# Mixture of experts: compact token positions ordered by chunk, then expert, and an expert's tokens joined from three pieces

**Trace summary.** One profiled execution on the slowest core, in us unless ns is written; L12 is line 12 of the kernel. 1 busy time (PEld: TensorE's weight loads), 2 busy tenths in 40 slices (PEclk: granted clock), 3 DMA queues, 4 the chain that ended last, 5 costly groups with the idle time before them and its releaser, 6 DMA issues.

```text
span 1181.4 us, 14696 instructions
## 1 busy us (share of the span) xinstructions
PE 1036.7 (88%) x5476; PEld 566.5 (48%) x5477; DVE 367.2 (31%) x777; ACT 239.8 (20%) x462; POOL 115.7 (10%) x185
## 2 busy tenths in 40 slices
PE   5998999888997899997789879996968997999793
PEld 1344554444445565653354445553446654655351
DVE  4523300546646310000001474477270000000018
ACT  1320100102504011110001141892141111011012
POOL 5030600030000020000000230000000001000120
PEclk9999999998998899998889889998989999999987
DMA  9989770456746398999999772221094999999993
GB/s 326 408 245 310 217 234 0 161 180 249 282 145 248 130 339 296 398 396 399 397 394 398 285 250 71 72 72 71 1 351 157 373 397 398 394 363 394 395 402 123
DMA packets 118748, 316.57 MB, mean 268 GB/s; under 512 B 8650, under 2 KB 9835, under 8 KB 112477
## 3 DMA queue, kind: packets, MB, share of 16 engines
q1 hardware_dynamic: 105584, 286.34, 65.2%
q0 software_dynamic: 10336, 27.44, 7.4%
q10 hardware_dynamic: 2764, 1.92, 0.6%
HBM read 300.37 MB, written 15.31 MB: 267 GB/s over the span
## 4 chain that ended last, share of the span: by engine, by line
PE 66%; DMA 11%; DVE 7%; ACT 5%; SPq 5%; issue 3%; DVEq 2%; POOL 0%; ACTq 0%; POOLq 0%
PE ps L523 22%; PE ps L771 18%; PE ps L682 7%; PE ps L803 7%; PE ps L752 6%; DMA W<-in_moe_w_up 6%; DMA mods<-in_ada_w 3%; SPq L332 2%; PE ps L553 2%; SPq L337 2%; PE ps L540 2%; DMA W<-y_rows,row_i 1%; DMA y_rows<-hT 1%; ACT hT L1133 1%; SPq L330 1%
## 5 line engine op out<-in xcount | busy, mean ns | idle before, releaser
L523 PE MATMUL ps<-hT,W 128*128 128x384 f32 (+1 forms) x596 | 199.5, 494 | 3.0 <-ACT hT L1133 3.0
L771 PE MATMUL ps<-W,hT 128*64 128x256 f32 x1280 | 150.2, 396 | 18.9 <-DMA W<-in_moe_w_up 17.9
L523 PEld LDWEIGHTS ps<-hT,W 128*128 128x128 f32 x596 | 113.2, 191 | 88.5 <-issue 11.4
L771 PE MATMUL ps<-W,mods 128*64 128x256 f32 x1152 | 134.6, 394 | 19.6 <-DMA W<-in_moe_w_up 15.8
L1627 DVE TENSOR_TENSOR mods<-mods,ps 128x256 f32<-128x256 f32 x38 | 15.5, 420 | 399.7 <-ACT mods L1190 399.7
L803 PE MATMUL ps<-W,mods 128*64 128x512 f32 x608 | 136.3, 593 | 0.0
L771 PEld LDWEIGHTS ps<-W,hT 128*64 128x64 f32 x1280 | 94.9, 143 | 70.5 <-issue 29.7
L771 PEld LDWEIGHTS ps<-W,mods 128*64 128x64 f32 x1152 | 84.9, 142 | 65.6 <-issue 29.0
L682 PE MATMUL ps<-W,hT 128*128 128x512 f32 x192 | 87.2, 612 | 10.7 <-DVE hT L1872 9.6
L803 PEld LDWEIGHTS ps<-W,mods 128*64 128x64 f32 x608 | 43.0, 137 | 75.5 <-issue 72.0
L752 PE MATMUL ps<-E,h 128*128 128x256 f32 x288 | 70.1, 405 | 9.8 <-DVE E L1556 7.4
(11 more groups left out here) (285 smaller groups left out, 946.5 us busy)
## 6 DMA issues: line engine op xcount, KB each, us to landing
W<-in_moe_w_gate SPq DMA_DIRECT2D x32, 2048.0 KB, 14.2
W<-in_moe_w_up SPq DMA_DIRECT2D x32, 2048.0 KB, 16.2
W<-in_moe_w_down SPq DMA_DIRECT2D x32, 2048.0 KB, 17.4
mods<-in_ada_w SPq DMA_DIRECT2D x30, 1024.0 KB, 5.1
W<-in_ada_w SPq DMA_DIRECT2D x18, 1024.0 KB, 9.9
W<-in_a_in_w SPq DMA_DIRECT2D x6, 2048.0 KB, 13.6
W<-in_c_in_w SPq DMA_DIRECT2D x4, 2048.0 KB, 8.6
y_rows<-hT POOLq DMA_DIRECT2D x44, 128.0 KB, 5.5
```

What stands on the lines that cost most here:

```text
L523: last = nc.tensor.matmul(out, a, b, start=(i == 0), stop=(i == len(pairs) - 1))
L771: last = nc.tensor.matmul(ps[64 * fh:64 * fh + 64, B_GU[r], col:col + 256], tok[:, k // 4, k % 4, :], w[:, k, 256 * fh:256 * fh + 256], st ...
```

**Old kernel.**

- time, median of 3 runs: 1181.83 us (1181.21 to 1183.32)
- profiled execution: its own time / its span: 1182.99 us / 1181.4 us
- TensorE matmul busy: 1036.7 us, 88%
- VectorE busy: 367.2 us, 31%
- ScalarE busy: 239.8 us, 20%
- DMA, mean over the span: 268 GB/s, 316.57 MB
- gather matmuls, L752: 288 records, 70.1 us busy, 405 ns mean
- expert gate and up matmuls, L771: 2432 records, 284.8 us busy
- share of the ending chain: TensorE / DMA / VectorE: 66% / 11% / 7%

**Task.**

```python
def moe(h, router_w, router_b, w_gate, w_up, w_down):
    scores = jax.nn.sigmoid((h @ router_w).astype(jnp.float32))
    ...                                   # top 2 of 16 experts, inside one group of 4
    gates = jnp.sum(jax.nn.one_hot(idx, N_EXPERTS) * w[..., None], axis=-2)
    hid = jnp.einsum('bld,edf->blef', h, w_gate)      # D 1024, F 512
    up = jnp.einsum('bld,edf->blef', h, w_up)
    act = jax.nn.silu(hid) * up * gates[..., None].astype(h.dtype)
    return jnp.einsum('blef,efd->bld', act, w_down)
```

**Change tried.** The compact slots now run by chunk, and inside a chunk by expert. A chunk has exactly 256 slots, so a gather unit reads one chunk alone. All six units are issued ahead of the branch and of expert 0. An expert's tokens now lie in three pieces; VectorE copies them one over the other's end into `hTg`, with offsets loaded from `counts`. The counts of each chunk come from two more matmul groups. The transposes of the `spread` matrices move from ahead of the last body to behind the first. `hTg` and `y_h` of odd experts move into the buffer of `h`.

```diff
@@ PE, moe @@
+                keep_clock(2, 2)
                 pe.wait_ge(s["rt_gates"], l + 1)
...
-                                    (tri, t1pad[:, 48:112])]).then_inc(s["pos_mm"], 1)
-                keep_clock(3, 1)
+                                    (tri, t1pad[:, 48:112])])
+                mm(ps[:, 3, 64:112], [(tri, t1pad[:, 48:96])])
+                mm(ps[:, 3, 112:160], [(ones, t1pad[:, 48:96])]).then_inc(s["pos_mm"], 1)
                 pe.wait_ge(s["pos_ready"], l + 1)
+                n_max = pe.value_load(counts[0:1, N_MAX:N_MAX + 1])
+                def gather(u):
+                    c, half = divmod(u, 2)
+                    pe.wait_ge(q["p_ready"], c + 1)
+                    if u >= 2:
+                        pe.wait_ge(q["pc_ev"], u)
+                    for k in range(4):
+                        last = nc.tensor.matmul(ps[:, UNIT_BANK[u] + k // 2, 2 * P * (k % 2):2 * P * (k % 2) + 2 * P],
+                                                h[:, c, P * (4 * half + k):P * (4 * half + k) + P], place[:, c, :], start=True, stop=True)
+                    last.then_inc(q["pc_mm"], 1)
+                for u in range(NU):
+                    gather(u)
...
-                    gather(0)
-                    gather(1)
                     gate_up(0, 0, count(0))
-                    body(0, gathers=((2, 3), (4,)))
-                    body(1, gathers=((5,),))
-                    with pe.Fori(2, NBODY - 1) as i:
+                    body(0)
+                    spread_transposes()
+                    with pe.Fori(1, NBODY - 1) as i:
                         body(i)
-                    spread_transposes()
                     body(NBODY - 1, last=True)
@@ DVE, moe @@
+                for c in range(TC):
+                    V.tensor_scalar(place[:, c, :], slot2, slot_j[:, 0, c:c + 1], None, ALU.is_equal)
                     v.drain()
+                    V.scalar_tensor_tensor(place[:, c, :], slot2, slot_j[:, 1, c:c + 1], place[:, c, :], ALU.is_equal, ALU.add).then_inc(q["p_ready"], 1)
...
                     def staged(e, b):
                         n = v.value_load(counts[0:1, bass.ds(e, 1)])
+                        at = [0] + [v.value_load(counts[0:1, bass.ds(e + o, 1)], min_val=0, max_val=2 * CAP) for o in (SEG1, SEG2)]
+                        if isinstance(e, int) and e == 0:
+                            off = [0, 0, 0]
+                        else:
+                            off = [v.value_load(counts[0:1, bass.ds(e + (OFFS + NE * c), 1)], min_val=0, max_val=2 * P) for c in range(TC)]
...
-                        def half(r):
-                            o = v.value_load(counts[0:1, bass.ds(e + NE, 1)], min_val=0, max_val=2 * T - CAP * r)
-                            return V.tensor_copy(hTg[b][:, r], hTc[:, :, :, bass.ds(o + CAP * r, CAP)])
+                        def copy(c, r):
+                            return V.tensor_copy(hTg[b][:, :, bass.ds(at[c] + CAP * r, CAP)].rearrange("p (a k) s -> p a k s", a=2),
+                                                 hTc[:, :, :, bass.ds(off[c] + (2 * P * c + CAP * r), CAP)])
                         with v.If(n > CAP):
-                            ready()
-                            half(1)
-                        ready()
-                        half(0).then_inc(q["st_ready"], 1)
+                            for c in range(TC):
+                                ready(c)
+                                copy(c, 1)
+                                v.drain()
+                        for c in range(TC):
+                            ready(c)
+                            last = copy(c, 0)
+                            if c < TC - 1:
+                                v.drain()
+                        last.then_inc(q["st_ready"], 1)
```

More of the change, by code:

```diff
@@ L132, in build @@
         c0_t = sb("c0", 2048)
-        parH = sb("parH", 48)
         parR = sb("parR", 104)
@@ L136, in build @@
         rw = sb("rw", KD * 32)[:, :].rearrange("p (k e) -> p k e", k=KD)
-        small = sb("small", 64)
+        small = sb("small", 56)
         hyp = sb("hyp", 4, FFN)
@@ L161, in build @@
         modC = sb("modC", 96)
+        parH = modC[:, 0:48]
         rows_m = sb("rows_m", P, 64)[:, :]
@@ L218, in build @@
         acc = mods[:, 0, 0:3, :]
-        NU = 2 * (2 * T // (2 * P))
-        SLOTS = 2 * T + CAP
+        NU = 2 * TC
+        SLOTS = 2 * T + 2 * CAP
         hTc = mods_t[:, :].rearrange("p (a x) -> p a x", a=2)[:, :, 0:4 * SLOTS].rearrange("p a (k s) -> p a k s", k=4)
[L223 to L227, removed]
+        silu_h, act_h = (mods_t[:, 3584 + 512 * i:4096 + 512 * i].rearrange("p (r n) -> p r n", r=2) for i in range(2))
+        actT_h = mods_t[:, 4608:5120].rearrange("p (r j n) -> p r j n", r=2, j=2)
+        hTg = [t[:, 0:2048].rearrange("p (k s) -> p k s", k=KD) for t in (hT_t, h_t)]
+        y_h = [t[:, 2048:3072].rearrange("p (r n) -> p r n", r=2) for t in (hT_t, h_t)]
+        place = E[:, 1024:1792].rearrange("p (c n) -> p c n", c=TC)
         slot2 = E[:, 2704:2704 + 2 * P]
@@ L230, in build @@
         slot_t = E[:, 3248:3344].rearrange("p (a c e) -> p a c e", a=2, c=TC)
-        slot_j = [E[:, 3344 + 8 * i:3350 + 8 * i].rearrange("p (a c) -> p a c", a=2) for i in range(3)]
-        off_b = E[:, 3200:3217]
+        slot_j = E[:, 3344:3350].rearrange("p (a c) -> p a c", a=2)
+        off_b = E[:, 3200:3248].rearrange("p (c e) -> p c e", c=TC)
+        start2 = E[0:1, 3024:3040]
         pos_s = E[:, 2960:3008].rearrange("p (c e) -> p c e", c=TC)
@@ L237, in build @@
         row_i = ctx.enter_context(nc.sbuf_tensor("row_i", [P, 2 * TC], mybir.dt.uint32))
-        counts = ctx.enter_context(nc.sbuf_tensor("counts", [1, 2 * NE + 1], mybir.dt.int32))
+        counts = ctx.enter_context(nc.sbuf_tensor("counts", [1, 6 * NE + 1], mybir.dt.int32))
         cnt_f = E[0:1, 2608:2609]
@@ L248, in build @@
         spreadT = c0_t[:, 0:1536].rearrange("p (e r t) -> p e r t", e=2, r=2)
+        N_MAX, SEG1, SEG2, OFFS = 2 * NE, NE, 2 * NE + 1, 3 * NE + 1
+        UNIT_BANK = (0, 4, 0, 4, 0, 4)
         B_CB = (0, 1, 2, 3, 4, 7)
@@ L487, in moe_pool @@
                                 for a in range(2):
-                                    pool.dma_start(dst[0, a], y_h[64 * a:64 * a + 64, b]).then_inc(q[f"y_st{b}"], 16)
+                                    pool.dma_start(dst[0, a], y_h[b][64 * a:64 * a + 64]).then_inc(q[f"y_st{b}"], 16)
                             with pool.Else():
@@ L491, in moe_pool @@
                                 for a in range(2):
-                                    pool.dma_start(dst[0, a, :, 0:1, :], y_h[64 * a:64 * a + 64, b, 0:1]).then_inc(q[f"y_st{b}"], 16)
+                                    pool.dma_start(dst[0, a, :, 0:1, :], y_h[b][64 * a:64 * a + 64, 0:1]).then_inc(q[f"y_st{b}"], 16)
                     pool.wait_ge(q["gu_mm"], NE)
@@ L692, in moe @@
                 mm(ps[:, 3, 0:64], [(ones, t1pad[:, 32:96]), (ones, t1pad[:, 16:80]), (ones, t1pad[:, 0:64]),
-                                    (tri, t1pad[:, 48:112])]).then_inc(s["pos_mm"], 1)
-                keep_clock(3, 1)
+                                    (tri, t1pad[:, 48:112])])
+                mm(ps[:, 3, 64:112], [(tri, t1pad[:, 48:96])])
+                mm(ps[:, 3, 112:160], [(ones, t1pad[:, 48:96])]).then_inc(s["pos_mm"], 1)
                 pe.wait_ge(s["pos_ready"], l + 1)
-                with pe.If(pe.value_load(counts[0:1, 2 * NE:2 * NE + 1]) > 2 * CAP):
+                n_max = pe.value_load(counts[0:1, N_MAX:N_MAX + 1])
[10 more added lines that the diff above has]
+                    gather(u)
+                with pe.If(n_max > 2 * CAP):
+                    pe.wait_ge(q["pc_ev"], NU + 1)
+                    with pe.Fori(0, NBODY) as i:
+                        base = i * BT
                     with pe.Fori(0, NBODY) as i:
@@ L741, in count @@
                         return pe.value_load(counts[0:1, bass.ds(e, 1)])
[L743 to L754, removed]
                     def gate_up(i, b, n):
@@ L758, in gate_up @@
                         pe.wait_ge(gu_ld[b], i * 32 + (32 * (NBODY * l + 1)))
[L759 to L762, removed]
+                        pe.wait_ge(q["st_ready"], e + 1)
                         pe.wait_ge(q["act_ready"], e + 2)
                         def half(r):
-                            tok = hTc[:, :, :, CAP * r:CAP * r + CAP] if isinstance(e, int) and e == 0 else hTg[b][:, r]
+                            tok = hTg[b][:, :, CAP * r:CAP * r + CAP]
                             for w, col in ((wg[b], 0), (wu[b], 256)):
@@ L770, in half @@
                                     for fh in range(2):
-                                        last = nc.tensor.matmul(ps[64 * fh:64 * fh + 64, B_GU[r], col:col + 256], tok[:, k // 4, k % 4, :],
+                                        last = nc.tensor.matmul(ps[64 * fh:64 * fh + 64, B_GU[r], col:col + 256], tok[:, k, :],
```

(104 more changed lines are left out.)

**Predicted.** The prediction took the weight stream as the bound, with TensorE savings counting only where the stream starts earlier or stalls less; 12 + 3 + 7 - 2 = 20 us saved gave 1161 us, range 1151 to 1171.

**Outcome.** The edit cost 3.2% of the run time.

The changed kernel takes 1219.53 us (median of 4 runs, 1216.78 to 1221.94) against 1181.52 us: 1.0319 times the time before, 95% interval 1.0299 to 1.0339, 38 us slower.

The account below looks back on a forecast made before the run.

Parts of the forecast that it names:

- the stream of weights bounds the experts: Both layers' experts: one expert's weights stream in 15.8 us, TensorE needs about 11.7 us for one half.
- The 23 us for an up matrix: Late in both layers, TensorE was said to wait 23 us for an up matrix.
- the gathers shrink and the early stall comes back: First experts: a gather unit falls from 48 to 8 matmul records less 40, stall saving 12 us first layer, 3 us second.
- the 12 that were counted on: First layer's two slow slices, 339 and 296 GB/s where 398 is possible: 12 us of stall, all expected back.
- expert 0 starts 3.5 us earlier per layer: Gather ahead of the branch, needing one chunk's place matrix: 3.5 us earlier per layer, after added matmul groups and copies.
- the longer staging adds about 2 us and is hidden: VectorE, per expert: two or five more 0.43 us copies, about 2 us with waits and loads, hidden where the stream leads.
- there is room for it: The added copies run during the down step; 2 us taken off for the second layer's two-half experts.
- the 4 us that TensorE idles per expert: TensorE's idle time at each expert, 4 us, which must be gone for the slower outcome of about 1220 us.
- The way to the other side: Staging exposed at every expert, 2 us x 30 = 60 us less 20, about 1220 us; slower given 0.06.
- 22 counted on: The gains before the staging's 2 us: 12 and 3 us of stall, 7 us for expert 0.
- the 7 us for an earlier expert 0: The sum's term for the earlier gather ahead of expert 0: 3.5 us in each layer.

**Why the prediction was wrong.**

The main cause of the outcome: the staging of an expert's tokens on VectorE grew to 6.0 us for one half and 8.2 us for two, it starts only behind the activation product of the expert before, and TensorE has nothing to do meanwhile but the down matmuls of 3.6 us and short transposes. So TensorE waits, as a rule, 3.8 us ahead of a one-half expert and 5.9 us ahead of a two-half one. With only the order of staging and product swapped, the kernel took 1167.65 us instead of 1219.53.

- **That the stream of weights bounds the experts.** Right for the kernel before (33.7 us of waits for the up matrix) and for the swapped kernel (51.8 us). In the changed kernel TensorE has no such wait of note: the bound went over to the loop of VectorE and TensorE, and the stream got holes of its own (266 to 341 GB/s), since a buffer is released later: the queue that asks for the gate matrices waits 254.9 us for TensorE, where it waited 145.2. Two figures of this step were misread. The 23 us for an up matrix are the length of a transfer on the chain; TensorE's longest wait for one was 5.9 us. And TensorE needs 10.9 us for an expert of one half (481.57 to 492.43 in the kernel before), not 11.7.
- **That the gathers shrink and the early stall comes back.** Right in mechanism. Gather matmuls went from 70.1 to 26.4 us, the down matrix of expert 2 was asked for at 433.86 instead of 445.07, expert 2 of the first layer started 7.8 us earlier, and with the order swapped the stream ran at 398 GB/s from 440 to 520 us, where it had run at 345. Worked out from this window, (398 - 345) x 80 / 398 is 10.7 us of the 12 that were counted on.
- **That expert 0 starts 3.5 us earlier per layer.** Right in the first layer, half of it in the second, and lost again at once. Counted from the third normalization of the layer, expert 0 started 40.6 us after it instead of 44.2, and in the second layer 40.0 instead of 41.9. What the gathers had waited for was a branch on TensorE's queue, 6.2 us long, which ended at 390.65, 0.16 us before them. They now stand ahead of it, but TensorE takes another branch between the last copy for expert 0 and its first matmul, 2.5 us in the first layer and 2.9 in the second. So TensorE waits 4.3 and 4.7 us there, and the matmuls of expert 0 take 9.4 us and not 7.1. Expert 1 starts only 1.2 us earlier in the first layer and 0.3 us later in the second.
- **That the longer staging adds about 2 us and is hidden. This step failed.** From the end of the product to the end of the last copy the staging took 1.6 us for one half in the kernel before (545.91 to 547.47) and 2.1 us for two (489.88 to 491.97); it takes 6.0 and 8.2 us after. So it grew by 4.4 and 6.1 us, two and three times what was put down. The 0.43 us per copy was right (for two halves there are four more copies, not five); the term that was mis-sized is the register loads. The time to the first copy is 4.1 us and not 1.1, since each of five offsets takes 0.74 us on VectorE's queue, 3.7 us in all. With constant offsets, where the copies read fixed places and not the expert's own tokens, the first copy came 0.3 us after the product and the whole staging took 1.9 us. The Trainium skill, "DMA: Bandwidth & Descriptors", section "Latency and other measured facts", gives a `tensor_load` a floor of about 600 ns. The trace has the load alone at 0.30 us, half of that, and here the measurement decides.
- **That there is room for it.** The room was taken as the 4 us that TensorE idles per expert. Behind the product TensorE has work for only 2.5 us: in the kernel before the product ended at 489.88 and the next matmuls started at 492.43. Six microseconds stick out by 3.5, which is nearly the 3.8 us seen. This costs time where TensorE sets the pace. Where it had waited for the stream as long, the wait for the copies only took that wait's place: from expert 8 to 11 of the first layer the changed kernel needs 48.8 us and the kernel before 49.5. The loss lies elsewhere: 14.3 us from expert 4 to 6 of the first layer (28.9 us before, 43.2 after), and 22.6 us from expert 4 to 9 of the second (81.4 before, 104.0 after), the run with the two-half experts, for which the prediction took 2 us off; 5.6 and 7.5 us more from expert 11 to 13 of the two layers.
- **What was left out: the clock.** Most waits of this length were followed by matmuls at a lower granted clock, 0.57 and then 0.73 of full speed, so that a half took 8.8 us and not 7.1; between half rate (1.2 GHz) and full rate (2.4 GHz) these shares are mixtures of the two. With three matmuls that nothing reads put into each wait from expert 3 on, the granted clock behind the wait of expert 9 was 1.00, its half took 7.13 us, and the kernel 1200.48 us: 19 us of the loss come by the clock. The Trainium skill, "TensorE: Matmul & The Clock Gate", Part 1, puts it so that the default is throttled and activity releases the throttle. The trace agrees with 0.57 after 3.8 us without a matmul and 1.00 at the end of the same expert.
- **The way to the other side** was named with 1220 us: longer staging exposed, 2 us at each of 30 experts, on the condition that the 4 us that TensorE idles per expert are gone. That the number came out is luck: the staging grew by more than 2 us, the clock came on top, and experts at which TensorE had waited for the stream anyway lost nothing. The condition was a sound one, but it holds in some stretches of a layer and not in others, and so it was no matter of all or nothing.

What of the forecast gain was real: 13.9 us with the order swapped, against 22 counted on before the 2 us for the staging were taken off. (20 us off 1181.8 are 1162, not 1161.) Most of the missing 8 us belongs to the 7 us for an earlier expert 0: in the profiled execution of the swapped kernel expert 1 starts 1.1 us earlier in the first layer and 0.6 us later in the second, for the same branch and the same slow matmuls at expert 0. Where the rest went was not tried; profiled executions differ by as much.

**What to carry to other kernels.**

A helper step that stands between two uses of the busiest engine is to be priced from its trigger to its last instruction, register loads included, and set against the time that the engine has other work after the same trigger. What sticks out costs time in the stretches where that engine sets the pace, and nothing where it would wait as long for something else; spare time on average tells neither. An offset in a register is not free: here each took 0.74 us, more than the 0.43 us copy that it served. If such a step needs nothing of the step ahead of it in its engine's order, put it first: this alone turned a loss of 38 us into a gain of 14.

**What was not expected of the hardware.**

- Copies at loaded addresses stood 0.71 us apart, with drains between, and those at constant addresses 0.57 us, though each copy took 0.43 us in both.
- A load of one offset to a register took 0.30 us on VectorE's queue, and 0.74 us with its arithmetic and bounds check.
- The branch on TensorE's queue that took 2.5 and 2.9 us ahead of expert 0 took 0.2 us in the median of its 32 times.
- A wait cost nearly half as much again through the clock: 3.8 us idle, and 1.7 us on the 7.1 us of matmuls behind it.
